# Expert-weight loads after Wo are held until the first two experts' gathered rows have landed

## The diff under test

The four chunks that follow Wo (seven in layer 0) are no longer asked for at the end of the norm's part of the sync engine's work, but in the expert layer's part, behind a wait for the gathered rows of experts 0 and 1. In layer 0 the chunks also land in other slots, since the three new slots are now taken first.

```diff
@@ output_norm, sync
             sp.dma_start(core.tokens[128 * t:128 * t + tile_rows(t), :], final_rows[0:tile_rows(t), t, :]).then_inc(core.tokens_stored, 16)
-        feed.upto(sp, 4, stop, early_slots)
         core.used_at_block = used_at_block + 4
@@ expert_layer, sync
     def sync(sp):
+        for e in range(2):
+            sp.wait_ge(xl[e], 16)
         feed.upto(sp, 0, stop, every)
@@ program
-                ahead = [(core.used, MOE0_END, early_slots), (core.used + 4, MOE0_END, early_slots)]
+                ahead = [(core.used, MOE0_END, early_slots)]
...
-            ahead = [(core.used, MOE1_END, every), (core.used + 4, MOE1_END, every)]
+            ahead = [(core.used, MOE1_END, every)]
```

## What the kernel has to compute

```python
def hier_moe(x, w_gc, b_gc, w_gf, b_gf, w_gate, w_up, w_down):
    xt = x.reshape(-1, D_MODEL)
    pc = jax.nn.softmax((xt @ w_gc + b_gc).astype(jnp.float32), axis=-1)
    pg, gi = lax.top_k(pc, 1)
    ...
    pe, ei = lax.top_k(pf, MOE_TOP_K)
    pe = pe / jnp.sum(pe, axis=-1, keepdims=True)
    expert_id = gi * MOE_EXPERTS_PER_GROUP + ei
    comb = ...
    for e in range(MOE_EXPERTS):
        h = jax.nn.silu(xt @ w_gate[e]) * (xt @ w_up[e])
        y = y + comb[:, e:e + 1] * (h @ w_down[e])

def trunk(x, shift_init, wkv_init, kv_past, p):
    for layer in range(DEPTH):
        h = ...                                   # RWKV-7 time mix (layer 0), dilated attention (layer 1)
        x = layer_norm(ALPHA * x + h, p['ln_g'][layer, 0], p['ln_b'][layer, 0])
        m = hier_moe(x, ...)
        x = layer_norm(ALPHA * x + m, p['ln_g'][layer, 1], p['ln_b'][layer, 1])
```

## Where the time went without the edit

| | before |
|---|---|
| median of 3 runs | 1721.96 us (1720.33 to 1723.42) |
| the profiled execution | 1710.88 us, span 1709.1 us, granted clock 0.968 |
| PE busy | 1572.6 us (92%) |
| PE weight loads busy | 1160.8 us (68%) |
| DVE busy | 584.1 us (34%) |
| ACT busy | 364.6 us (21%) |
| POOL busy | 196.4 us (11%) |
| DMA | 331.32 MB, mean 194 GB/s |

### Profiler output for the unedited kernel

How to read it: one execution, slowest core, us unless ns; L and a number is a source line. 1 busy time by engine, 2 the same in 40 slices (tenths; PEclk the granted TensorE clock), 3 DMA queues, 4 the chain that set the end, 5 groups by cost and what they waited for, 6 DMA issues and landing times. The chain is left out here.

```text
span 1709.1 us, 46599 instructions
## 1 busy us (share of the span) xinstructions
PE 1572.6 (92%) x20620; PEld 1160.8 (68%) x20620; DVE 584.1 (34%) x1561; ACT 364.6 (21%) x911; POOL 196.4 (11%) x190
## 2 busy tenths in 40 slices
PE   7999999997899899999959999999999989999980
PEld 6878868885668455555548788887878755555550
DVE  5121445665464421212154010005755522121215
ACT  1123334432501011111132001104650101111113
POOL 1000014643400300000020000000000020000002
PEclk9999999999889999999989999999999999999995
DMA  9500001000550999999981186661125389999984
GB/s 287 180 33 25 1 2 36 29 29 29 183 210 25 332 369 377 385 377 379 374 249 64 43 154 130 126 117 63 65 79 208 138 272 381 377 385 377 387 319 156
DMA packets 218262, 331.32 MB, mean 194 GB/s; under 512 B 70504, under 2 KB 117408, under 8 KB 218064
## 3 DMA queue, kind: packets, MB, share of 16 engines
q1 hardware_dynamic: 193648, 285.33, 49.0%
q0 software_dynamic: 8208, 25.57, 5.6%
q10 hardware_dynamic: 16208, 17.44, 2.9%
HBM read 295.94 MB, written 32.39 MB: 192 GB/s over the span
## 5 line engine op out<-in xcount | busy, mean ns | idle before, releaser
L2062 PE MATMUL bank<-ring_extra,xT 128*32 128x256 f32 x3600 | 201.0, 382 | 0.9 <-DVE xT L1740 0.9
L2529 PE MATMUL bank<-x_early,ring 128*128 128x256 f32 (+1 forms) x768 | 171.1, 383 | 3.2 <-DMA ring<-in_b_w_q 1.7
L2062 PEld LDWEIGHTS bank<-ring_extra,xT 128*32 128x32 f32 x3600 | 115.2, 110 | 79.4 <-issue 4.3
L2529 PEld LDWEIGHTS bank<-x_early,ring 128*128 128x128 f32 x768 | 144.9, 190 | 26.1 <-issue 2.6
L2062 PE MATMUL bank<-ring,xT 128*32 128x256 f32 x2544 | 141.3, 380 | 0.9 <-DVE xT L1740 0.9
L1745 DVE TENSOR_TENSOR sg<-sg,bank 128x128 f32<-128x128 f32 x96 | 27.0, 281 | 295.9 <-ACT sg L1927 295.9
L2062 PEld LDWEIGHTS bank<-ring,xT 128*32 128x32 f32 x2544 | 81.4, 110 | 55.4 <-issue 2.0
L1927 ACT ACTIVATE sg<-bank 128x128 f32<-128x128 f32 x96 | 26.6, 277 | 351.3 <-PE bank L2062 351.3
L386 PE MATMUL bank<-mix,ring 128*128 128x260 f32 x448 | 100.5, 384 | 0.0
L2080 PE MATMUL bank<-ring_extra,hT 128*32 128x256 f32 x1680 | 96.6, 380 | 0.4 <-issue 0.4
L386 PEld LDWEIGHTS bank<-mix,ring 128*128 128x128 f32 x448 | 84.5, 190 | 15.3 <-ACT k L568 2.4
(11 more groups left out here) (428 smaller groups left out, 2320.6 us busy)
## 6 DMA issues: line engine op xcount, KB each, us to landing
ring_extra<-in_moe_w_gate SPq DMA_DIRECT2D x75, 512.0 KB, 10.4
ring_extra<-in_moe_w_up SPq DMA_DIRECT2D x75, 512.0 KB, 12.7
ring_extra<-in_moe_w_down SPq DMA_DIRECT2D x37, 1024.0 KB, 14.9
ring<-in_moe_w_down SPq DMA_DIRECT2D x29, 1024.0 KB, 15.0
ring<-in_moe_w_gate SPq DMA_DIRECT2D x57, 512.0 KB, 10.3
ring<-in_moe_w_up SPq DMA_DIRECT2D x57, 512.0 KB, 13.0
ring<-in_a_w_rkv SPq DMA_DIRECT2D x12, 1024.0 KB, 10.3
expert_out<-yo ACTq DMA_DIRECT2D x128, 96.0 KB, 6.4
```

Of the source, the lines that this page charges most:

```text
L2062: ins = pe.matmul(ps[u][32 * q:32 * q + 32, 0:256], xT[:, kt, 32 * u:32 * u + 32], gate_up(w, kt % 2, q), start=kt == 0, stop=kt == KT - 1)
L2529: ins = pe.matmul(ps[2 * (job % 3) + h][:, 0:n], w[:, kt_, rr, :], z[:, kt_, lo:lo + n], start=kt_ == 0, stop=kt_ == 7)
```

## On the chip

The edit cost 2.0% of the run time.

| | before | after |
|---|---|---|
| median of the timed runs | 1721.14 us (1715.36 to 1723.42) | 1753.32 us (1752.01 to 1757.81) |
| ratio | 1 | 1.0199, 95% interval 1.0173 to 1.0225 |
| span of the profiled execution | 1709.1 us | 1756.0 us |

The change makes the kernel 32.2 us slower, where about 2 us were forecast.

What follows compares the result with a forecast made beforehand. TensorE was taken as bound by the scatter and list chain before expert 2, so net gain 0; 0 to 2 us lost per layer sum to 0 to 4, about +2 us: 1723.8 us, between 1720 and 1728.5.

Steps and rivals of the forecast that it cites:

- The backlog of weights stays within the ring's lead: Expert layers: about 15 us of delayed weight loads are absorbed, since TensorE never waits for weights there.
- The gathers: Before expert 0, layer 0: at most the 3.59 us wait ends, lost again waiting for expert 2; layer 1 gains nothing.
- The chain of lists: Scatters, lists and gather before expert 2's rows: 0 to 2 us longer in layer 0, 0 to 2 more in layer 1.

## Review

### Why the prediction was wrong

The change held back the expert weights that are loaded after Wo until the rows of experts 0 and 1 had landed; 1723.8 us were forecast, 1753.3 us measured against 1721.1 us.

- **The main cause, which the prediction does not contain: a turned order of slots.** By asking for the held chunks in one go, the change let the three new slots of layer 0 (a slot is one buffer of the ring of weights) be filled before the four that the projection Wo had used. Seven of every fourteen later chunks sit in another slot, two K/V weight chunks end up in the two slots that are kept for query weights, and the early request for two query chunks during the K/V products is skipped. TensorE then stands 20.02 us at the start of the attention for weights that were there before the change; 20.5 us are lost at this place in the trace. With the loads held exactly as in the change but in the old order of slots the kernel took 1732.8 us; with the new order and no hold at all, 1742.6 us against 1719.0 us. So some 21 to 24 of the 32 us have nothing to do with how long the loads are held. The new order alone cost 1.38%, the hold alone 0.71%, both together 1.99%, so each price stands by itself. The description of the change did say that the chunks land in other slots; the prediction followed the times of the loads and not the slots they go to.

- **"The backlog of weights stays within the ring's lead" failed.** The page before shows no wait for weights, and the prediction took this as room. There was little: in the trace before the change the DMA engines were full at 375 to 384 GB/s, an expert's 7.1 MB take an estimated 18.8 us at 376 GB/s, and TensorE needs 17.1 us for them. The time from a chunk's request to its use fell from 35.4 us at expert 4 to 23.3 us at expert 14, and at the end loads landed 1 to 5 us before their use. The prediction had the backlog about right, at 15 us, but not what the lead had shrunk to by the last experts. With every load held the DMA engines ran at 40 GB/s while the rows of layer 0 were routed, instead of 350 to 409, and part of this was paid for in the last experts, as waits of up to 1.6 us. The hold cost 13.8 us in all (1732.8 against 1719.0 us), 2.8 of them in layer 1. Of the 11 us of layer 0 some 8.5 fall in the last experts and behind them; the other 2.6 us fall at the first experts, and what makes them is open. With the loads of layer 1 alone held, until gate and up of expert 0 were done, the kernel took 1733.8 us against 1716.8 us; with only three of layer 0's seven chunks held, 1720.1 us against 1716.8 us, no measurable difference (ratio 0.9990 to 1.0030).

- **The gathers behaved as forecast, in direction, and nothing of it was kept.** The prediction let the change end at most the wait of 3.59 us for expert 0's rows in layer 0, and lose that again in a longer wait for expert 2's. TensorE no longer waits the 3.59 us. From the last store of rows to the first use of gathered rows it took 16.1 us instead of 18.2: 2.1 us were gained, most of the rest of the wait being taken by the filler matmuls (on constants, run while the rows are on their way), which ran 6.69 us instead of 5.38 us. Their granted clock was 0.54 and then 0.60 (568 to 572 and 572 to 576 us), mostly the lower of the two levels, 1.2 GHz; before the change it was 0.57 and then 1.00 (564 to 568 and 568 to 572 us). In the 4 us ahead of these windows TensorE had been busy for 1.75 us after the change and 2.06 us before it. The gain was then lost, and by another way than forecast: not in a wait for expert 2's rows, which is gone too, but in expert 0 itself, which took 21.6 us instead of 13.8; what makes it longer is open. The Trainium skill, "DMA: Bandwidth & Descriptors", section "Issuing engines are not separate DMA queues", says that transfers asked for by the sync, scalar and GpSimd engines run on the same 16 DMA engines and interleave. The trace agrees as far as it goes: from the gather's issue to its first use there were 7.7 us beside the weights and 5.7 us without them, when TensorE was at its filler almost until then.

- **The chain of lists was sized too high.** Scatters, lists and the gather of expert 2 were to get 0 to 4 us longer under the moved loads. In layer 0 the waits for scatters and lists were 6.76 + 4.79 us against 6.89 + 4.61, 0.05 us more; in layer 1 5.98 + 5.67 us against 5.71 + 5.35, 0.6 us more. And this chain ended no wait of TensorE after the change: it turned the rows of expert 2 without waiting, in both layers.

- **The repeated gaps come from a late stream.** After the change gaps of 1.55 to 1.61 us repeat in three of the last experts of layer 0, and they are gone in the run with three chunks held, which has the same number of slots. The Trainium skill, "Perfetto Trace Analysis", section "Optimization Strategy", says that the same gap repeating on the engine that should be saturated can mean too few buffers for the next tile. Here it was a stream that started late, not the count of slots.

### What to carry to other kernels

Before a load is delayed, compare the rate at which its stream arrives with the rate at which it is used, and follow the distance from request to use through the stage: a stage without a single wait for weights can be living on a lead that is nearly used up at its end. Where slots are handed out by age, the order of the requests decides where everything behind them lies; after a change of order, look for later code that names slots by number. When only the order is to change in time, keep the slots, and change one of the two at a time.

### What the runs showed of the hardware that was not expected

In the first expert of a layer TensorE shows gaps of 0.75 to 1.5 us after groups of one to five matmuls, with no wait behind them that the profile shows, over some 5 to 7 us. They stand there with the burst of loads beside them (582.69 to 586.91 us after the change), before the burst (1382.41 us with the longer hold) and where nothing was held back in that layer (1380.71 to 1384.98 us in layer 1 with three chunks held in layer 0), but not in the profile of before, nor in layer 0 of the run with the new slots and no hold. So the hold is not needed to make them. Whether it makes them worse is not settled: from the turning of its own rows to the turning of expert 1's, expert 0 of layer 0 took 21.6 and 21.8 us in the two profiles with all seven chunks held, and 13.8 to 18.6 us in the five others; in layer 1 it took 20.8 us in the four profiles with the loads held and 12.2, 18.2 and 20.7 us in the three without. What makes these gaps is open, and whether they are there without a profile as well.
